# Mixture-of-experts output: per-block results scaled and accumulated into the residual rows, instead of stored and gathered back

### What does this kernel compute?

```python
def hierarchical_moe(h, w_rg, b_rg, w_re, b_re, w_g, w_u, w_d):
    ...
    gate = p_g[:, None] * w_top / jnp.sum(w_top, axis=-1, keepdims=True)
    e_id = g_sel[:, None] * EXPERTS_PER_GROUP + i_top
    ...
    dest = pad_start[e_s] + (jnp.arange(a_) - start[e_s])
    n_blocks = (a_ + MOE_BLOCK - 1) // MOE_BLOCK + N_EXPERTS
    xs = jnp.zeros((n_rows, h.shape[1]), h.dtype).at[dest].set(h[tok_s])
    ...
    def expert_block(args):
        xb, e = args
        hid = jax.nn.silu(xb @ w_g[e]) * (xb @ w_u[e])
        return hid @ w_d[e]
    ys = lax.map(expert_block, (xs.reshape(n_blocks, MOE_BLOCK, -1), blk_e)).reshape(n_rows, -1)
    contrib = ys[dest] * gate_s[:, None].astype(ys.dtype)
    return jax.ops.segment_sum(contrib, tok_s, num_segments=t_)
...
        x = x + y.reshape(b_, s_, d_)
    return rmsnorm(x, norm_final_g)
```

### Which lines change?

The table of a block now also holds, for each of its 128 rows, the gate and the residual row that the result belongs to; rows of a block that hold no token point at 128 spare rows behind the residual. The block's result is multiplied by its gates as it leaves PSUM, into one of two buffers, and GpSimd adds it to the residual rows in memory with an accumulating indirect transfer. Each such transfer waits until the one before it has landed. GpSimd's order is changed with it: in step b it fetches the gates of block b, gathers block b+1, then scatters block b-1. The combine stage only loads, norms and stores residual rows, unrolled.

```diff
@@ route_phase
-                o(dve.tensor_tensor(high_hot[:], rows_of(blk_id[:], 2 * NT), over(hi_f, NBLK), ALU.is_equal))
+                o(dve.tensor_tensor(high_hot[:, :, 0, :], rows_of(blk_id[:], 2 * NT), over(hi_f, NBLK), ALU.is_equal))
+                o(dve.tensor_tensor(high_hot[:, :, 1, :], high_hot[:, :, 0, :],
+                                    over(gate[:].rearrange("p t k -> p (t k)"), NBLK), ALU.mult))
...
-                dve.tensor_copy(rows[:], rps[:])
+                o(dve.tensor_copy(val[:], rps[:, 0, :]))
+                dve.tensor_copy(weight[:], rps[:, 1, :])
+                dve.tensor_scalar(rows[:], val[:], -1.0, 0.0, ALU.add, ALU.max)
+                o(dve.tensor_scalar(pad[:], val[:], 0.0, spare[:, 0:1], ALU.is_equal, ALU.mult))
+                dve.scalar_tensor_tensor(out=outs[:], in0=val[:], scalar=-1.0, in1=pad[:], op0=ALU.add, op1=ALU.add)
@@ expert_phase, GpSimd
+                def gates(b, u):
+
+                    pool.wait_ge(s["y_low"], upto(b - 2))
+                    pool.wait_ge(s["y_high"], upto(b - 2))
+                    pool.sem_inc(pool_go, 1)
+                    pool.tensor_copy(gcol[u][:], weight[:, bass.ds(b, 1)]).then_inc(gate_ok, 1)
+
+                def scatter(b, u, first=False):
+
+                    if not first:
+                        pool.wait_ge(y_out, 16 * b)
+                    pool.sem_inc(y_free, 1)
+                    pool.tensor_copy(oidx[u][:], outs[:, bass.ds(b, 1)]).then_inc(out_idx_ok, 1)
+                    pool.wait_ge(out_idx_ok, b + 1)
+                    pool.wait_ge(s["y_low"], upto(b))
+                    pool.wait_ge(s["y_high"], upto(b))
+                    pool.sem_inc(pool_go, 1)
+                    pool.indirect_dma_start(out=x3[:, :], out_offset=bass.IndirectOffsetOnAxis(ap=oidx[u][:, 0:1], axis=0),
+                                            in_=y[u][:], in_offset=None, compute_op=ALU.add).then_inc(y_out, 16)
+
                 def step(b, u, pair, first, last):
                     if first:
                         gather(0, 0)
+                    gates(b, u)
                     if not last:
                         gather(b + 1, 1 - u)
-
-                steps(pool, step)
+                    if not first:
+                        scatter(b - 1, 1 - u)
+                    if last:
+                        scatter(b, u)
@@ expert_phase, ScalarE (VectorE's half is changed in the same way)
+                def result(b, u):
                     act.wait_ge(s["down_mm"], upto(b))
-                    act.wait_ge(y_out, 16 * (b + 1))
-                    act.activation(y[:, 512:], yps[:, 1, :], ACT.Copy).then_inc(s["y_high"], 1)
-                    act.wait_ge(s["y_high"], upto(b))
-                    act.wait_ge(s["y_low"], upto(b))
-                    act.dma_start(ys[bass.ds(b * P, P), :], y[:]).then_inc(y_out, 16)
+                    act.wait_ge(gate_ok, b + 1)
+                    act.wait_ge(y_free, b + 1)
+                    act.activation(y[u][:, 512:], yps[:, 1, :], ACT.Copy, scale=gcol[u][:, 0:1]).then_inc(s["y_high"], 1)
@@ combine_phase
+                for t in range(NT):
+                    u = t % DEPTH
+                    if t >= DEPTH:
+                        sp.wait_ge(done, t - DEPTH + 1)
+                    sp.dma_start(xin[u][:], x3[t * P:(t + 1) * P, :]).then_inc(x_in[u], 16)
...
-                        pool.indirect_dma_start(out=dst[u][:], out_offset=None, in_=ys[:, :],
-                                                in_offset=bass.IndirectOffsetOnAxis(ap=idx[u][:, k:k + 1], axis=0)
-                                                ).then_inc(arrived[u], 16)
...
+                    act.activation(sq[:, u, :], xin[u][:], ACT.Square, scale=D ** -0.5, accum_out=ss[u][:]).then_inc(ss_ok, 1)
...
+                    dve.scalar_tensor_tensor(out=res[u][:], in0=xin[u][:], scalar=rs[u][:, 0:1], in1=gb[:],
+                                             op0=ALU.mult, op1=ALU.mult).then_inc(done, 1)
```

More of the change, by code:

```diff
@@ L1666, with route_phase @@
 TOTAL = 4 * NBLK
-def route_phase(nc, c, b_rg, b_re, logits, dest, gate, rows, table, preload):
+def route_phase(nc, c, b_rg, b_re, logits, rows, outs, weight, table, preload):
     NR = GROUPS + EXPERTS
@@ L1696, in route_phase @@
         place, part, destf = sb("place", [P, NT, EXPERTS]), sb("part", [P, NT, EXPERTS]), sb("destf", [P, NT, 2])
+        dest = sb("dest", [P, NT, 2], I32)
         hi_i, lo_i = sb("hi_i", [P, NT, 2], I32), sb("lo_i", [P, NT, 2], I32)
@@ L1699, in route_phase @@
         low_hot = [sb(f"low_hot{u}", [P, ROUND, P]) for u in range(2)]
-        high_hot = sb("high_hot", [P, 2 * NT, NBLK])
-        cps, rps = ps("cps", [P, 2, NT * EXPERTS]), ps("rps", [P, NBLK])
+        high_hot = sb("high_hot", [P, 2 * NT, 2, NBLK])
+        gate = sb("gate", [P, NT, 2])
+        val, pad, spare = sb("val", [P, NBLK]), sb("pad", [P, NBLK]), sb("spare", [P, 1])
+        cps, rps = ps("cps", [P, 2, NT * EXPERTS]), ps("rps", [P, 2, NBLK])
         bias_in, set_ok, ask_exp, exp_ok, count_ok, count_mm, hot_ok, hot_used, rows_mm, step_dve, step_pool = (
@@ L1719, in _ @@
                 o(pool.iota(row_id[:], [[1, P]], base=0, channel_multiplier=0, **real))
-                o(pool.iota(token[:], [[P, NT]], base=0, channel_multiplier=1, **real))
+                o(pool.iota(token[:], [[P, NT]], base=1, channel_multiplier=1, **real))
+                o(pool.iota(spare[:], [[0, 1]], base=SEQ + 1, channel_multiplier=1, **real))
                 o(pool.memset(keep[:], 1.0))
@@ L1744, in _ @@
                         pe.wait_ge(hot_ok, n // ROUND + 1)
-                    last = pe.matmul(rps[:], low_hot[n // ROUND % 2][:, n % ROUND, :], high_hot[:, n, :],
-                                     start=(n == 0), stop=(n == 2 * NT - 1))
+                    last = pe.matmul(rps[:].rearrange("p a b -> p (a b)"), low_hot[n // ROUND % 2][:, n % ROUND, :],
+                                     high_hot[:, n, :, :].rearrange("p a b -> p (a b)"), start=(n == 0), stop=(n == 2 * NT - 1))
                     if n % ROUND == ROUND - 1:
@@ L1833, in _ @@
                 hi_f, lo_f = (x[:].rearrange("p t k -> p (t k)") for x in (hi, lo))
-                o(dve.tensor_tensor(high_hot[:], rows_of(blk_id[:], 2 * NT), over(hi_f, NBLK), ALU.is_equal))
+                o(dve.tensor_tensor(high_hot[:, :, 0, :], rows_of(blk_id[:], 2 * NT), over(hi_f, NBLK), ALU.is_equal))
+                o(dve.tensor_tensor(high_hot[:, :, 1, :], high_hot[:, :, 0, :],
+                                    over(gate[:].rearrange("p t k -> p (t k)"), NBLK), ALU.mult))
                 for k in range(2):
-                    last = dve.tensor_tensor(high_hot[:].rearrange("p (t k) b -> p t k b", k=2)[:, :, k, :],
-                                             high_hot[:].rearrange("p (t k) b -> p t k b", k=2)[:, :, k, :],
-                                             over(token[:], NBLK), ALU.mult)
+                    here = high_hot[:, :, 0, :].rearrange("p (t k) b -> p t k b", k=2)[:, :, k, :]
+                    last = dve.tensor_tensor(here, here, over(token[:], NBLK), ALU.mult)
                 o(last)
@@ L1883, in load_down, with expert_phase @@
                  w_down[bass.ds(e, 1), :, :].rearrange("a (k p) n -> p (a k) n", p=P)).then_inc(done, 16)
-def expert_phase(nc, c, h4, w_gate, w_up, w_down, rows, table, ys, raw, first_in):
+def expert_phase(nc, c, h4, w_gate, w_up, w_down, rows, outs, weight, table, x3, raw, first_in):
     ND = DE // P
@@ L1907, in expert_phase @@
         hT = sb("hT", [P, 2, ND, P], F32R)
-        y = sb("y", [P, D])
+        y = [sb(f"y{u}", [P, D]) for u in range(2)]
+        oidx = [sb(f"oidx{u}", [P, 1], I32) for u in range(2)]
+        gcol = [sb(f"gcol{u}", [P, 1]) for u in range(2)]
         xps, hps = ps("xps", [P, 2, 512]), ps("hps", [P, DE])
@@ L1913, in expert_phase @@
         s = {n: sem(n) for n in names}
-        gu_dma, dn_dma, gu_raw, dn_raw, idx_ok, pool_go, y_out, passed = (sem(n) for n in (
-            "gu_dma", "dn_dma", "gu_raw", "dn_raw", "idx_ok", "pool_go", "y_out", "passed"))
+        gu_dma, dn_dma, gu_raw, dn_raw, idx_ok, pool_go, y_out, passed, gate_ok = (sem(n) for n in (
+            "gu_dma", "dn_dma", "gu_raw", "dn_raw", "idx_ok", "pool_go", "y_out", "passed", "gate_ok"))
+        out_idx_ok, y_free = sem("out_idx_ok"), sem("y_free")
         x_in = [sem(f"x_in{u}") for u in range(2)]
@@ L1989, in step @@
                         gather(0, 0)
+                    gates(b, u)
                     if not last:
                         gather(b + 1, 1 - u)
-                steps(pool, step)
+                    if not first:
+                        scatter(b - 1, 1 - u)
+                    if last:
+                        scatter(b, u)
+                pool.sem_inc(y_free, 1)
+                step(0, 0, 0, True, False)
+                gates(1, 1)
+                gather(2, 0)
+                scatter(0, 0, first=True)
```

(94 more changed lines are left out.)

### Where does the old version spend its time?

How to read it: one execution, slowest core, us unless ns; L and a number is a source line. 1 busy time by engine, 2 the same in 40 slices (tenths; PEclk the granted TensorE clock), 3 DMA queues, 4 the chain that set the end, 5 groups by cost and what they waited for, 6 DMA issues and landing times. The chain is left out here.

```text
span 3214.2 us, 42033 instructions
## 1 busy us (share of the span) xinstructions
PE 2723.3 (85%) x13264; PEld 2083.6 (65%) x13264; DVE 1274.3 (40%) x2109; ACT 1105.7 (34%) x2387; POOL 378.6 (12%) x658
## 2 busy tenths in 40 slices
PE   5499998978979889779977799999499999999910
PEld 3166665665665765668866488887478888888710
DVE  2323323165273471662101233333445454544445
ACT  4211111276384482671012222222044443443321
POOL 1011111412012011100000000000000000000034
PEclk7799998989899899889989799999599999999955
DMA  5000000010000000023343112221356565456167
GB/s 185 20 7 10 13 10 14 2 28 7 22 9 5 25 9 2 8 91 118 137 131 92 60 70 79 79 79 67 111 183 236 194 230 193 173 206 215 73 246 250
DMA packets 145624, 296.58 MB, mean 92 GB/s; under 512 B 14928, under 2 KB 60256, under 8 KB 145504
## 3 DMA queue, kind: packets, MB, share of 16 engines
q1 hardware_dynamic: 125056, 220.67, 20.0%
q0 software_dynamic: 11376, 41.42, 3.7%
q10 hardware_dynamic: 9072, 33.03, 2.6%
HBM read 228.51 MB, written 66.58 MB: 92 GB/s over the span
## 5 line engine op out<-in xcount | busy, mean ns | idle before, releaser
L912 DVE TENSOR_REDUCE diff_nmx<-diff_sps 128x1 f32<-128x512 f32 (+3 forms) x320 | 188.5, 606 | 178.8 <-PE diff_sps L1030 178.2
L2111 PE MATMUL exp_gups<-exp_wh,exp_xT 128*128 128x512 f32 x624 | 251.1, 402 | 4.7 <-DVE exp_wl L2064 3.5
L2113 PE MATMUL exp_gups<-exp_wh,exp_xT 128*128 128x512 f32 x624 | 247.7, 397 | 0.0
L2112 PE MATMUL exp_gups<-exp_wl,exp_xT 128*128 128x512 f32 x624 | 247.7, 397 | 0.0
L2064 DVE TENSOR_TENSOR exp_wl<-raw,exp_wh 128x1024 fp32r<-128x1024 f32 x192 | 220.9, 1220 | 40.4 <-ACT exp_wh L2014 38.4
L1015 PE MATMUL diff_sps<-hT,wd 128*128 128x512 f32 x512 | 222.6, 597 | 16.6 <-ACTq L817 8.5
L842 ACT ACTIVATE diff_pr<-diff_sps,diff_nmx 128x512 f32<-128x512 f32 (+3 forms) x320 | 198.0, 623 | 80.2 <-DVE diff_nmx L912 77.6
L1048 PE MATMUL diff_ops<-diff_v,diff_aT 128*128 128x128 f32 x1088 | 169.4, 301 | 34.7 <-ACT diff_aT L849 34.6
L2014 ACT ACTIVATE exp_wh<-raw 128x1024 fp32r<-128x1024 f32 x192 | 185.6, 1053 | 22.2 <-issue 22.1
L1210 PE MATMUL cross_sc<-wqk,cross_hT 128*128 128x512 f32 x768 | 186.6, 403 | 2.0 <-DVE cross_hT L1570 2.0
L1015 PEld LDWEIGHTS diff_sps<-hT,wd 128*128 128x128 f32 x512 | 97.6, 191 | 139.1 <-issue 130.3
(11 more groups left out here) (318 smaller groups left out, 4811.4 us busy)
## 6 DMA issues: line engine op xcount, KB each, us to landing
raw<-in_w_e_gate SPq DMA_DIRECT2D x16, 2048.0 KB, 10.6
raw<-in_w_e_up SPq DMA_DIRECT2D x16, 2048.0 KB, 16.7
raw<-in_w_e_down SPq DMA_DIRECT2D x16, 2048.0 KB, 7.6
ys<-exp_y ACTq DMA_DIRECT2D x47, 512.0 KB, 4.9
norm_xin<-in_x SPq DMA_DIRECT2D x16, 512.0 KB, 3.4
out_mixin<-mixed SPq DMA_DIRECT2D x16, 512.0 KB, 5.1
out_xin<-in_x SPq DMA_DIRECT2D x16, 512.0 KB, 4.6
x<-out_x2t SPq DMA_DIRECT2D x16, 512.0 KB, 3.0
```

The source lines that it names most:

```text
L912: dve.tensor_reduce(nmx[i % 2][:, m, k:k + 1], sps[:, s % BANKS, 0:width(i, k)], AX, ALU.max, negate=True).then_inc(max_ok, 1)
L2111: pe.matmul(dst, left[:, 0, k, :], wh[:, cols], start=first, stop=False)
L2112: pe.matmul(dst, left[:, 0, k, :], wl[:, cols], start=False, stop=False)
L2113: return pe.matmul(dst, left[:, 1, k, :], wh[:, cols], start=False, stop=last)
```

### How long did it take before?

| what | value |
|---|---|
| median of three runs | 3216.88 us |
| profiled execution | 3215.92 us, span 3214.2 us |
| PE, DVE, ACT, POOL busy | 85%, 40%, 34%, 12% |
| DMA, whole span | 296.58 MB, mean 92 GB/s |
| 16 loads of an expert's gate, up and down weights, 2048 KB each | 10.6, 16.7 and 7.6 us from issue to landing |
| 47 stores of a block's result, 512 KB each | 4.9 us from issue to landing |
| the one-hot comparison of 128x1504 elements in the routing stage (L1834) | 1.7 us |

### What did the forecast say?

The prediction took the combine stage to be bound by its transfers and the expert stage by TensorE, with late gathers showing in full. Its sum was 3217 - 58 + 80 + 30 + 4 = 3273 us, range 3195 to 3340 us.

### Did it help?

New time over old: 1.0626, so slower.

The kernel after takes 3421.73 us (median, 3415.94 to 3424.19) where the kernel before, timed beside it, takes 3217.91 us. The ratio is 1.0626, 95% interval 1.0602 to 1.0651. The profiled execution has a span of 3414.2 us, 200 us more than before.

The account below looks back on a forecast made before the run.

Parts of the forecast that it names:

- The combine stage, forecast at 65 us: Combine stage: without the gathers, 17 MB at the old 277 GB/s take some 65 us, 58 us less.
- Steps with a new expert: Expert stage: late gather behind eviction and scatter makes TensorE wait 5 to 6 us at each of 15 changes, 80 us.
- Steps without a change have the slack for it.: Expert stage: steps in which the expert does not change absorb the later gather, so no loss was counted there.
- The unused blocks, forecast at 30 us more: 8 unused blocks, 44 us before: scatters each wait for the last one's landing, 9 us a block, adding about 30.
- The 4 us forecast for routing: Routing stage: the wider one-hot work adds about 4 us.
- The route to the other side: Expert stage: accumulating transfer lands about as fast as plain; change costs 2 us, tail 12; 3205 us; faster: chance 0.18.

### Why was the prediction wrong?

The prediction was 3273 us, with a range of 3195 to 3340; measured were 3421.7 us. The direction and the place of the main loss were right. Two losses were sized too small, the waits at a new expert and the unused blocks, and two were put at nothing, the waits in the steps behind a new expert and the slower clock.

**Main cause.** In the changed order GpSimd asks for the rows of block b+1 only after the result of block b-2 has left PSUM and its scatter is issued. The gather, the fetch of these rows, then sets out beside the loads of the next weights, and TensorE waits for it in 29 of the steps with used blocks. With the gather alone asked for one step earlier, all accumulating scatters kept, the kernel took 3172.9 us, 248.8 us less than the changed kernel and 1.4% faster than the kernel before, and the expert stage up to the last of the 39 used blocks went from 926.8 us back to 719.2 (720.7 before).

**The combine stage, forecast at 65 us, 58 us less than before.** Right mechanism, gain mis-sized: it took 53 us instead of 124, a gain of 71. The term took the old rate of 277 GB/s; without the gathers the stage moved 327 GB/s.

**Steps with a new expert, forecast at 5 to 6 us of waiting each, 80 us in all.** The late gather is shown, but its waits were sized too small: 14 of 5.9 to 8.0 us and one of 3.0 us, some 104 us. Three parts make them up. With only the wait until the older block's result has left PSUM put into the kernel before, 14 of these steps waited 4.4 to 5.3 us, and a gather took 9.1 us in one of them against a median of 4.4: it set out together with 4 MB of weights. At the last change of expert, behind which nothing is loaded, the same kernel's gather landed after 4.3 us and TensorE waited 0.2 us. So nearly all of this waiting is contention with the weights. I had named that contention and priced it too low; the trace of the kernel before already had 15 gathers beside these loads that took 7.1 to 8.1 us, which the median of 4.4 hides. Cutting these loads to an eighth brought the waits to 0.8 to 1.9 us and the kernel from 3357.3 to 3274.1 us. The Trainium skill, "DMA: Bandwidth & Descriptors", section "Queues, rings and completion order", states that each engine takes turns between the queues that have work, a packet from each; the trace agrees, with 9.1 us beside the loads and 4.4 us without. The rest comes from the scatter ahead in GpSimd's order: with it the gather set out 4.3 us after VectorE began to take the result, without it 1.9 us, and at the last change of expert TensorE waited 3.0 us instead of 0.2.

**"Steps without a change have the slack for it."** This step of the argument failed for the steps right behind a new expert: there were 14 waits of 2.8 to 3.4 us in them, some 43 us. The gather was issued 4.5 us after the scatter there, as the scatter's issue took 1.6 us, not 1, and a copy of 128 numbers took 2.3 us instead of 0.2 while VectorE rounded the down weights. The end of that rounding then started the load of the next 2 MB of down weights, 0.3 us behind the gather, and the gather took 8.2 to 8.6 us. In the one such step without a load, with the same scatter and the same copy, it landed after 4.5 us and TensorE did not wait; the steps further from a change did not wait either. With the scatter as a plain transfer, without the add, the gather set out 1.4 us ahead of that load, landed after 4.3 to 5.0 us, all 14 waits went and the kernel took 3325.6 us.

**The clock, not in the sum at all.** TensorE was busy 52 us longer for the same matmuls (764.4 us against 712.8), since after a long wait they ran at the lower level of the granted clock: between 2961 and 2965 us, behind a wait of 6.3 us, the granted clock was 0.50, the 1.2 GHz level, and 0.97 in the 4 us after. The Trainium skill, "TensorE: Matmul & The Clock Gate", section "HAM oscillation — how this bites in real kernels", describes this pattern, waits for transfers between bursts of matmuls that throw the clock back; the trace agrees, with 0.91 in this stage against 0.99 when the gather came a step earlier.

**The unused blocks, forecast at 30 us more.** They cost 64 us more, 108 instead of 44. The price used was that of scatters following one another. What closed was a longer loop: gather, transposes, the result out of PSUM, scatter issue, next gather, 13.6 us a round. At the end some 12 us more went by while the last scatters waited for one another. The late gather alone, in the kernel before, made 30 us of the 64; with the gather a step earlier and all scatters kept, the blocks took 67 us, and there the chain of scatters that I had priced at 9 us a block did set the pace, at 7.1 to 7.4 us.

**What the parts add to.** Used blocks: 108 us for the late request, another 23 for a plain scatter ahead of it (851.9 - 828.5), and another 75 for the add, 206 in all. They are additions in this order, not independent prices: with the gather early the used blocks took 719.2 us, so the last two together cost nothing there. Against the forecast, the steps with a new expert lost 24 us more, the steps behind them 43, the clock 52 and the unused blocks 34, and the combine stage gave 13 back: 140 of the 149 us between 3273 and 3421.7. The first long wait of the unused blocks, 9.7 us, falls ahead of the last used result and into none of these. The 4 us forecast for routing can't be told from the rest, as the stage's first transposes start anywhere from 2325 to 2335 us in these traces.

**The route to the other side**, that a scatter as fast as a plain transfer would leave 3205 us: a plain one did land in 3.4 us in the median, and the kernel still took 3325.6 us. What kept the kernel from being faster was the order, not the kind of transfer.

### What carries over to other kernels?

When a new transfer is put into an engine's program, look at what stands behind it: a prefetch that was a whole step early becomes late if it is moved behind a wait for a result, even though nothing about it changed. Price it at the moment at which it now sets out, not by its median: the event that frees the result may free a buffer whose reload starts at the same time. And where TensorE is the limit, add the slow clock behind each long wait to the wait itself.

### What did the runs show of the hardware?

An accumulating indirect transfer of 128 rows of 4 KB took GpSimd 1.6 us to issue and landed after 6.2 us; the same one without the add took 1.0 and 3.4 us. These are medians. With no load of weights under way, a gather issued 2.7 us behind the accumulating one landed after 4.7 to 5.7 us, one issued 2.1 us behind the plain one after 4.0 to 4.5.

A gather of 512 KB took 7.1 to 8.1 us in the kernel before where it set out 5.9 to 8.1 us behind two loads of 2 MB that were still under way, and 8.5 to 9.3 us with only the late gather added, where it set out up to 1.7 us behind the first of them. Being issued first spared it only by a margin: with the down weights 0.3 us behind, the gather took 8.2 to 8.6 us, with them 1.4 us behind (and a plain scatter ahead) 4.3 to 5.0.

The two rows are GpSimd's copies of 128 row numbers in the kernel after, first those of the gather, right behind a scatter issue, then those of the scatter, behind a wait; the third number is the mean in ns.

```profile
L1992 POOL COPY exp_idx<-rows 128x1 int32 (+1 forms) x47 | 57.4, 1222 | 46.9 <-PEq L2144 43.7 <-PE exp_xps L2151 3.2
...
L2011 POOL COPY exp_oidx<-outs 128x1 int32 (+1 forms) x47 | 8.6, 183 | 154.3 <-DMA x<-exp_y,exp_oidx 154.3
```

The same size of copy takes 183 ns alone and 1222 ns on average behind the issue of an accumulating transfer, up to 2.3 us beside VectorE's rounding. Whether the issue or VectorE holds it up was not separated.

After the 14 long waits of the kernel after, 5.9 to 8.0 us, the eight transposes always ran at the lower clock (1.97 us for eight, not 1.04); after the 15 waits of 2.8 to 3.4 us they took 1.64 to 1.97 us in five cases and 1.09 to 1.26 us in ten.
